# The place of the forward multiplications in VectorE's order within the mLSTM

## What was changed

In the DVE's loop, the multiplications of a forward unit (even u) are put ahead of the minimum of the backward unit that follows. For odd u the order stays: first the minimum of the next unit, then the multiplications. The other engines' programs stay as they are.

```diff
             mask(0)
             for u in range(2 * MH + 1):
+                if u % 2 == 0 and u < 2 * MH:
+                    weigh(u)
                 if u + 1 < 2 * MH:
                     mask(u + 1)
-                if u < 2 * MH:
+                if u % 2:
                     weigh(u)
                 if u >= 1:
                     keep_num(u - 1)
```

## The computation

```python
def step(carry, inp):
    ...
    dlog = jnp.where(tril, b[..., :, None] - b[..., None, :] + igc[..., None, :], -jnp.inf)
    m_row = jnp.maximum(g_inter, jnp.max(dlog, axis=-1))
    w = jnp.exp(dlog - m_row[..., None])
    s = jnp.einsum('bhtd,bhsd->bhts', qc, kc) * w
    num = jnp.einsum('bhts,bhsd->bhtd', s, vc) + ...
    den = jnp.sum(s, axis=-1) + ...
    h = num / jnp.maximum(jnp.abs(den), jnp.exp(-m_row))[..., None]
...
h_f = mlstm_scan(q, k, v, g[0, 0], jax.nn.log_sigmoid(g[0, 1]))
h_b = flip(mlstm_scan(flip(q), flip(k), flip(v), flip(g[1, 0]), flip(jax.nn.log_sigmoid(g[1, 1]))))
h = (h_f + h_b).transpose(0, 2, 1, 3)
```

## Where the time went without the edit

| what | value |
|---|---|
| time, median of 3 runs | 2218.88 us (2214.19 to 2219.89) |
| the profiled execution | 2216.64 us, span 2214.8 us |
| busy: PE, DVE, ACT, POOL | 1990.0, 674.5, 585.2, 675.6 us |
| mLSTM loop in the trace | from about 1515 to 1583 us |
| granted PE clock, 1515 to 1533 and 1533 to 1547 us | 0.85 and 0.88 |
| granted PE clock, 1547 to 1562 and 1562 to 1583 us | 0.77 and 0.76 |
| PE busy, 1600 to 1640 us | 40.00 of 40.00 us, clock 1.00 |
| DMA, 1840 to 1880 us (experts) | 427 GB/s, busy share 1.01 |

### Profiler output for the unedited kernel

The page is one execution under the profiler, slowest core; times in us unless marked ns, Lnnn a source line. Parts: engine busy times, 40 slices in busy tenths (PEclk is TensorE's granted clock), DMA queues, the critical chain, the costliest instruction groups (busy, mean ns, idle before and its releaser), DMA issues.

```text
span 2214.8 us, 29293 instructions
## 1 busy us (share of the span) xinstructions
PE 1990.0 (90%) x10761; PEld 1429.0 (65%) x10762; DVE 674.5 (30%) x1112; ACT 585.2 (26%) x984; POOL 675.6 (31%) x382
## 2 busy tenths in 40 slices
PE   8997899999999999999999999997895898777774
PEld 6874688888888878888888776765684332222221
DVE  2348641111034235101003666543537010000002
ACT  2126423333212222333222223654421000000000
POOL 4422134444434452444443433331241011011100
PEclk9997999999999999999999999999897899999998
DMA  7411023233223342323223332220156899999996
GB/s 210 113 52 54 20 86 95 95 96 102 92 71 105 99 129 85 96 95 95 95 95 95 100 95 67 67 77 1 57 197 254 341 423 426 426 426 426 424 420 244
DMA packets 155408, 362.55 MB, mean 164 GB/s; under 512 B 16671, under 2 KB 88863, under 8 KB 130752
## 3 DMA queue, kind: packets, MB, share of 16 engines
q1 hardware_dynamic: 142880, 341.35, 41.7%
q10 hardware_dynamic: 7664, 11.71, 2.0%
q0 software_dynamic: 4784, 8.40, 1.0%
HBM read 355.64 MB, written 14.68 MB: 167 GB/s over the span
## 4 chain that ended last, share of the span: by engine, by line
PE 70%; DMA 16%; DVE 11%; issue 2%; ACT 1%; POOL 0%; SPq 0%; POOLq 0%; DVEq 0%; ACTq 0%
PE ps L1772 20%; PE ps L1774 20%; PE ps L1773 20%; DMA wpair<-l_expert 13%; PE ps L2296 5%; DMA xg<-x2d,nowi 2%; PE ps L2194 1%; DVE hres L1170 1%; DVE nmax L1250 1%; PE ps L2175 1%; DVE attn L1260 1%; DVE ratio L1257 1%; DVE hres L1165 1%; PE ps L2121 1%; PE ps L2132 0%
## 5 line engine op out<-in xcount | busy, mean ns | idle before, releaser
L1016 POOL TENSOR_TENSOR wlo<-wraw,whi 128x1024 fp32r<-128x1024 f32 (+2 forms) x244 | 570.8, 2344 | 928.7 <-ACT whi L651 928.1
L1772 PE MATMUL ps<-xhi,whi 128*128 128x512 f32 (+2 forms) x1196 | 461.6, 386 | 1.7 <-DVE v L1398 1.6
L1774 PE MATMUL ps<-xhi,wlo 128*128 128x512 f32 (+2 forms) x1196 | 459.0, 384 | 0.0
L1773 PE MATMUL ps<-xlo,whi 128*128 128x512 f32 (+2 forms) x1196 | 458.7, 383 | 0.0
L651 ACT CAST whi<-wraw 128x1024 fp32r<-128x1024 f32 (+2 forms) x244 | 245.9, 1014 | 608.7 <-PE ps L1774 571.2
L2296 PE MATMUL ps<-wpair,mx 128*32 128x512 f32 (+1 forms) x1920 | 223.2, 611 | 70.6 <-DMA wpair<-l_expert 69.4
L1772 PEld LDWEIGHTS ps<-xhi,whi 128*128 128x128 f32 x1196 | 225.2, 188 | 46.9 <-issue 2.4
L1774 PEld LDWEIGHTS ps<-xhi,wlo 128*128 128x128 f32 x1196 | 225.1, 188 | 43.5
L1773 PEld LDWEIGHTS ps<-xlo,whi 128*128 128x128 f32 x1196 | 225.2, 188 | 42.6
L2296 PEld LDWEIGHTS ps<-wpair,mx 128*32 128x32 f32 x1920 | 68.0, 112 | 224.5 <-issue 224.4
L1324 DVE TENSOR_TENSOR scr<-scr,ps 128x1024 f32<-128x1024 f32 x22 | 26.9, 1221 | 400.0 <-ACT scr L803 400.0
(11 more groups left out here) (383 smaller groups left out, 2362.3 us busy)
## 6 DMA issues: line engine op xcount, KB each, us to landing
wpair<-l_expert SPq DMA_DIRECT2D x180, 1024.0 KB, 26.0
wraw<-ffn_w_gate SPq DMA_DIRECT2D x88, 256.0 KB, 2.8
wraw<-ffn_w_up SPq DMA_DIRECT2D x88, 256.0 KB, 3.0
wraw<-ffn_w_down SPq DMA_DIRECT2D x44, 512.0 KB, 3.4
wraw<-w_in SPq DMA_DIRECT2D x36, 512.0 KB, 3.6
wraw<-attn_w_qkv SPq DMA_DIRECT2D x24, 512.0 KB, 8.7
wraw<-conv_w_in SPq DMA_DIRECT2D x96, 128.0 KB, 2.2
epair<-l_expert SPq DMA_DIRECT2D x12, 1024.0 KB, 16.9
```

Source lines behind the costliest of these rows:

```text
L1016: pool.tensor_tensor(l, wraw[:, s, :, 0:cols], h.bitcast(F32), ALU.subtract).then_inc(w_lo, 1)
L1772: pe.matmul(dst, ahi, bhi, start=start, stop=False)
L1773: pe.matmul(dst, ahi, blo, start=False, stop=False)
L1774: return pe.matmul(dst, alo, bhi, start=False, stop=stop)
```

## Expected

The prediction took a PE-DVE chain to bound the mLSTM loop, and PE, then expert loads, behind it. Gains of 11.7 us (waits) and 4 us (clock) less 1 us made nearly 15 us: 2204 us, range 2198 to 2212.

## Measured

About level: a run takes 0.49% less time than it did.

The changed kernel took 2207.67 us (median of 13 runs, 2204.36 to 2214.36) against 2219.42 us of the kernel before on the same chips (13 runs); the ratio is 0.9951, 95% interval 0.9940 to 0.9962. The profiled execution took 2205.70 us with a span of 2203.8 us, 11.0 us under the span before. Lines of PE stand two higher than before (L2194 is now L2196), those of the DVE up to L1536 are unchanged.

What follows compares the result with a forecast made beforehand.

Steps and rivals of the forecast that it cites:

- The main cause: mLSTM loop: PE's idle time ahead of forward numerators goes, about 2.9 us saved per head, 11.7 us in all.
- odd units keep their wait of about 1.2 us: mLSTM loop, odd (backward) units, whose order stays: their wait of about 1.2 us was to remain unchanged.
- about 1 us: End of the mLSTM loop: about 1 us lost where the last backward multiplication now comes late.
- The clock term: PE's numerators and rows in the loop: no gap means no clock drop; 4 us counted as gain.
- The passing on: Behind the mLSTM stage, PE and then expert loads waiting for PE's buffers: the shift should reach the end whole.
- The strongest other side: Backward minimum behind 2.07 us of forward multiplications: late exponentials lose four times 2.07 us, 2227 us; slower had chance 0.03.

## Looking back

### Why the prediction was right in direction and range, and where its sum was off

The prediction was 2204 us, from a gain of nearly 15 us; measured was a gain of 11.8 us between the medians (8.4 to 13.3 us by the interval of the ratio). In the profiled executions the loop itself gained 8.3 us, little more than half of what was counted; so that the median came within 4 us of the forecast is in part luck.

**The main cause, as forecast: PE no longer stands idle ahead of the forward numerators.** Before, the DVE could not start a forward unit's multiplications until it had done the minimum of the backward unit, and that waited for a row which PE issued behind the numerators of the unit before. This cost PE 11.8 us in four waits; with the multiplications first it costs 0.4 us. That this dependence is the cause, and not something else that moved with the DVE's order, shows from the run that left the DVE alone and issued the rows earlier on PE: the same wait fell to 0.4 us and the kernel took 2207.81 us, as with the change.

**The step that failed: "odd units keep their wait of about 1.2 us", and "about 1 us" for the late last multiplications.** Two of the three waits ahead of strengths stayed near 1.2 us, but that of the last head rose to 3.18 us, and the wait ahead of the last numerators rose from 0.83 us to 5.33 us. Together this is 6.5 us given back, where 1 us was counted: the term was too small, and the wait ahead of the strengths was put at no change at all. So the last head, from its strengths to the end of its numerators, became 2.8 us longer, while everything up to those strengths became 11.1 us shorter: the loop shrank by 8.3 us.

**Why: for the larger part, GpSimd holds up a tiny DVE operation that the change has put on the chain.** With the forward wait gone, the DVE's closing of a backward unit (its numerators divided and added, and the output gate) stands between one minimum and the next with no slack. Its first operations take 0.17 us alone, but 2.14 and 2.21 us beside GpSimd's subtraction of a weight tile (2.35 us), and they end when it ends. Before the change the DVE waited for rows anyway, 32.7 us in 8 waits, and the same two subtractions ran for the most part beside the multiplications (the closings behind these opened with 0.30 and 0.29 us). With ScalarE's casts, and so the subtractions, moved from the ends of units 3 to 6 to the ends of the odd units, the changed kernel fell to 2200.4 us, with the two waits at 1.20 and 3.13 us; the same move left the kernel before where it was, 2219.42 us, ratio 1.0000 (0.9987 to 1.0013). So 4.2 us of the 6.5 us go with the subtractions. The other 2.3 us, 3.13 us instead of 0.83 us ahead of the last numerators, stay with the order, and they alone are more than the 1 us counted.

The Trainium skill, page "SBUF — State Buffer", section "Who interferes with whom", says that a DVE instruction with two SBUF inputs contends with a GpSimd instruction that reads SBUF, and that one with at most one SBUF input, outside the modes that take both ports, does not. By that rule the two operations that open a closing (both inputs in SBUF) block, and the multiplications (one input in PSUM) do not. The trace agrees: four multiplications from 1550.14 us took their usual 2.07 us in all with a subtraction running beside them from 1550.98 us.

**The clock term: the mechanism was there, the size netted out.** Numerators together took 27.0 us before and 21.7 us after. Three of the four forward ones had run at a granted clock of 0.50 to 0.64 behind their gap; after the change all four had 1.00. Two rows got 1.0 us back. Against that the last head's strengths took 6.71 us instead of 3.70 us behind their new wait, at a clock of 0.55. Net 3.3 us, where 4 us was counted; that the two are close is chance, as the 3.0 us lost there were not foreseen. With 11.4 us of forward waits less 6.5 us of new ones this makes 8.2 us, which is the 8.3 us of the loop.

**The passing on: as forecast.** The load of `w_out` starts 9.84 us earlier, the first expert load 44.05 us behind it in both kernels, and the span ends 11.0 us earlier. Of that, 8.3 us is the loop's. The other 2.7 us lies outside it: 1.5 us was there before the loop began (1512.74 instead of 1514.26 us), in code that is the same in both, and the rest came behind it. Single executions place the loop's start between 1512.7 and 1517.2 us, so these are not put down to the change.

**The strongest other side** was that the minimum, put behind 2.07 us of forward multiplications, would make the exponentials late for every odd unit. It did not come true: the minimum of each of the four backward units started 0.10 to 0.35 us behind the end of its row. The last backward unit was late for another reason. Its multiplications started 2.5 us after its exponentials were done, because the DVE was still closing the backward unit before, with the operation of 2.21 us in it. With the subtractions moved away its numerators still waited 3.13 us, since PE has only one set of numerators left to do beside the last minimum, exponentials and multiplications. So in the last head the forward wait moved more than it vanished: 2.94 and 0.83 us before, 3.13 us with the subtractions out of the way. Whether the last head would do better in the old order stays open: with the old order for that head alone the kernel took 2207.75 us, and the intervals (0.9923 to 0.9962 against 0.9940 to 0.9962) don't tell the two apart.

### What to carry to other kernels

When an in-order engine stands at an operation that waits while the one behind it has all its inputs, swap the two; or let the engine that it waits for issue the awaited piece earlier, which here was worth the same. Before counting the gain, list what then stands on the chain without slack, down to operations of 0.2 us, and look in the trace for instructions of these groups that were already longer than their kind: in the kernel before, four of the closing operations took 1.06, 0.94, 0.30 and 0.29 us instead of 0.17 us and hid behind waits of the DVE or beside work of PE; two that had taken 0.17 and 0.30 us were the ones that took 2.21 and 2.14 us in the new order. The last round of a pipelined loop needs a sum of its own, since nothing is left there to run beside the late unit.

### What was not expected of the hardware

A blocked DVE operation shows as a busy one, not as an idle wait: 0.17 us became 2.14 and 2.21 us, and the table of waits has no line for it. What tells is that it ends with the subtraction (within 0.03 us), and that the DVE's busy time is 12.96 instead of 10.12 us for the same 21 instructions.

The granted clock did not fall behind every gap of the same length. Behind a wait of 2.94 to 2.96 us, twenty forward numerators took 2.50, 3.75 and 4.67 us within the loop of the kernel before, and 2.50 us behind 3.13 us in the run with the subtractions moved; behind 1.2 us strengths took 3.70 us in every kernel here, and behind 2.53 us (with the rows issued earlier on PE) and 3.18 us 5.40 to 6.71 us. A gain or loss of clock behind a gap, 0.1 to 3.0 us in these lines, is thus good for an estimate of about 2 us each, and not for a sum to the tenth: the kernel before with the casts moved lost 2.1 us in its loop that way, with the same waits.
